# Norm sums, routing chain, identity products and the order of places in a mixture-of-experts step

### What is the reference?

```python
def _ln(x):
    xf = x.astype(F32)
    mu = jnp.mean(xf, -1, keepdims=True)
    var = jnp.mean(jnp.square(xf - mu), -1, keepdims=True)
    return (xf - mu) * lax.rsqrt(var + LN_EPS)
...
    x = layer_norm(ALPHA * x + g1 * mix, p['ln1_g'], p['ln1_b'])
    hf = modulate(x, sh2, sc2).reshape(B * T, D_MODEL)
    ff = hier_moe(hf, p['w_grp'], p['b_grp'], p['w_exp'], p['b_exp'],
                  p['we_gate'], p['we_up'], p['we_down']).reshape(B, T, D_MODEL)
    x = layer_norm(ALPHA * x + g2 * ff, p['ln2_g'], p['ln2_b'])
```

```python
    grp_logits = (h @ w_grp + b_grp).astype(F32)
    g_sel = jnp.argmax(grp_logits, axis=-1)
...
    top_v, top_i = lax.top_k(sel_logits, TOP_K)
    e_w = jax.nn.softmax(top_v, axis=-1) * g_w[:, None]
    e_id = g_sel[:, None] * EXP_PER_GROUP + top_i
...
        return (jax.nn.silu(xb @ we_gate[e]) * (xb @ we_up[e])) @ we_down[e]
```

### Which lines change?

It has four parts.

- Norms: the row sums come from the `accum_out` of the operations that write the rows; ScalarE squares the centred rows with a sum, and takes the root. Before, VectorE's `bn_stats` and `bn_aggr` read the rows once more.
- Routing: fewer VectorE operations. The mask of the groups is one sum with a broadcast; the tiles' running counts are a third operand of the count products; block and place come from one number by shift and mask; the table names the pair alone, and the row is worked out from it; the softmax weights move behind the plan.
- TensorE multiplies the identity by itself (128x128) at points where it waits, paced by VectorE's steps; it reads the block count and the first key before it waits for the first gather.
- The numbers of the places in a block are laid in steps of 8 instead of 1: partition 4a+b of each 32 holds place a+8b.

```diff
-            link(pool.iota(ii[:, 0:CAP], pattern=[[1, CAP]], base=0, channel_multiplier=0))
+            link(pool.iota(ii[:, 0:CAP].rearrange("p (a b) -> p a b", b=4), pattern=[[1, CAP // 4], [CAP // 4, 4]], base=0,
+                           channel_multiplier=0))
             link(pool.tensor_copy(place_no[:], ii[:, 0:CAP]))
...
+            def root_rows(x, r, n):
+
+                sc.wait_ge(rstd_q, n)
+                link(sc.activation(ps[0:r, 6:8, :], x.rearrange("t (h n) -> t h n", h=2), ACT.Square, bias=mv[0:r, 1:2],
+                                   accum_out=mv[0:r, 4:5]))
+                sc.activation(mv[0:r, 2:3], mv[0:r, 4:5], ACT.Sqrt, bias=eps[0:r, :], scale=1.0 / D).then_inc(rstd_a, 1)
+
             for p, i in enumerate(ORDER):
-                for k in range(2):
-                    sc.wait_ge(rstd_q, 2 + 2 * p + k + 1)
-                    sc.activation(mv[0:rows(i), 2:3], mv[0:rows(i), 1:2], ACT.Sqrt).then_inc(rstd_a, 1)
+                root_rows(lt[0:rows(i), :], rows(i), 3 + 2 * p)
+                root_rows(x_tok[0:rows(i), i, :], rows(i), 4 + 2 * p)
...
-            def layer_variance(x, r, ask):
-
-                link(v.bn_stats(stats[0:r, 0, :], x[:, 0:512]))
-                link(v.bn_stats(stats[0:r, 1, :], x[:, 512:1024]))
-                link(v.bn_aggr(mv[0:r, 0:2], stats[0:r].rearrange("p a b -> p (a b)")))
-                link(v.tensor_scalar_add(mv[0:r, 1:2], mv[0:r, 1:2], LN_EPS))
-                v.sem_inc(ask, 1)
+            def beat(now=True):
+
+                if now:
+                    beats.append(steps[0])
+
+            def ask_root(r):
+
+                link(v.tensor_scalar_mul(mv[0:r, 1:2], mv[0:r, 0:1], -1.0 / D))
+                v.sem_inc(rstd_q, 1)
...
-                link(v.scalar_tensor_tensor(u, x, ALPHA, u, ALU.mult, ALU.add))
-                layer_variance(u, r, rstd_q)
-                link(v.scalar_tensor_tensor(u, u, mv[0:r, 0:1], lnp[0:r, 0, :], ALU.subtract, ALU.mult))
-                layer_rstd(r, rstd_a)
-                link(v.scalar_tensor_tensor(x, u, mv[0:r, 3:4], lnp[0:r, 1, :], ALU.mult, ALU.add))
-                layer_variance(x, r, rstd_q)
-                link(v.scalar_tensor_tensor(u, x, mv[0:r, 0:1], modvec(2, i), ALU.subtract, ALU.mult))
-                layer_rstd(r, rstd_a)
                 if p >= 2:
                     v.wait_ge(hf_out[p % 2], 16 * (p // 2))
                     await_job(v, ("ht", ORDER[p - 2]))
+                w = hf[p % 2][0:r, :]
+                link(v.scalar_tensor_tensor(u, x, ALPHA, u, ALU.mult, ALU.add, accum_out=mv[0:r, 0:1]))
+                beat(p == 4)
+                ask_root(r)
+                link(v.scalar_tensor_tensor(w, u, mv[0:r, 1:2], lnp[0:r, 0, :], ALU.add, ALU.mult))
+                beat(p == 4)
+                layer_rstd(r, rstd_a)
+                link(v.scalar_tensor_tensor(x, w, mv[0:r, 3:4], lnp[0:r, 1, :], ALU.mult, ALU.add, accum_out=mv[0:r, 0:1]))
+                beat(p == 4)
+                ask_root(r)
+                link(v.scalar_tensor_tensor(u, x, mv[0:r, 1:2], modvec(2, i), ALU.add, ALU.mult))
+                beat(p == 4)
+                layer_rstd(r, rstd_a)
...
-            mlg = ml.rearrange("p t (g e) -> p t g e", g=NG)
-            for i in range(TILES):
-                gb = g_eq[:, i, :].unsqueeze(2).to_broadcast([P, NG, EPG])
-                link(v.tensor_tensor(mlg[:, i], EL[:, i], gb, ALU.mult))
-                link(v.tensor_scalar(e_eq[:, i, :].rearrange("p (g e) -> p g e", g=NG), gb, -1.0, BIG, ALU.add, ALU.mult))
-            link(v.tensor_tensor(ml[:], ml[:], e_eq[:], ALU.add))
+            link(v.tensor_scalar(g_low[:], g_eq[:], -1.0, BIG, ALU.add, ALU.mult))
+            link(v.tensor_tensor(ml.rearrange("p t (g e) -> p t g e", g=NG), EL,
+                                 g_low.unsqueeze(3).to_broadcast([P, TILES, NG, EPG]), ALU.add))
...
+            link(v.tensor_tensor(M[:], OH[:, :, 0, :], OH[:, :, 1, :], ALU.add))
+            v.sem_inc(m_ready, 1)
+            link(v.tensor_copy(earlier[:, 0, :], M[:, 0, :]))
+            for i in range(1, 4):
+                link(v.tensor_tensor(earlier[:, i, :], earlier[:, i - 1, :], M[:, i, :], ALU.add))
+            v.sem_inc(m_ready, 1)
...
-            for i in range(TILES):
-                link(v.tensor_tensor(before[:, i + 1, :], before[:, i, :], rk[:, 1, i, :], ALU.add))
-            link(v.tensor_tensor(rank[:], rk[:, 0], before[:, 0:TILES, :], ALU.add))
-            cb = before[:, TILES, :].unsqueeze(2).to_broadcast([P, NE, SPLITS])
-            link(v.tensor_tensor(many[:], cb, m64.unsqueeze(1).to_broadcast([P, NE, SPLITS]), ALU.is_gt))
-            link(v.tensor_reduce(cnt[:, 0, :], many[:], AX, ALU.add))
+            link(v.tensor_scalar_add(cnt_i[:], slot_banks(("rk", 0))[:, 1, 0:NE], float(CAP - 1)))
+            link(v.tensor_single_scalar(cnt_i[:], cnt_i[:], 5, ALU.logical_shift_right))
+            link(v.tensor_copy(cnt[:, 0, :], cnt_i[:]))
             link(v.tensor_tensor_scan(cnt[:, 1, :], ones[:, 0:NE], cnt[:, 0, :], 0.0, ALU.mult, ALU.add))
+            beat()
             link(v.tensor_tensor(cnt[:, 2, :], cnt[:, 1, :], cnt[:, 0, :], ALU.subtract))
-
-            for k in range(2):
-                link(v.tensor_tensor(prod[:, :, k, :], OH[:, :, k, :], rank[:], ALU.mult))
-            link(v.tensor_reduce(r1[:], prod[:], AX, ALU.add))
...
+            link(v.tensor_tensor(prod[:], OH[:], rank.unsqueeze(2).to_broadcast([P, TILES, 2, NE]), ALU.mult))
+            beat()
+            link(v.tensor_reduce(at[:], prod[:], AX, ALU.add))
+            link(v.tensor_copy(at_i[:], at[:]))
+            link(v.tensor_single_scalar(block_no[:], at_i[:], 5, ALU.logical_shift_right))
+            link(v.tensor_single_scalar(place[:], at_i[:], CAP - 1, ALU.bitwise_and))
+            beat()
...
-            for m in range(2):
-                link(v.tensor_tensor(named[:, :, :, m], block_oh[:], wide(names[:, m], NBLK), ALU.mult))
...
-                link(v.scalar_tensor_tensor(hits[:], value, limit, weight, ALU.is_le, ALU.mult))
-                link(v.tensor_reduce(into, hits[:], AX, ALU.add))
+                link(v.scalar_tensor_tensor(hits[:], value, limit, weight, ALU.is_le, ALU.mult, accum_out=into))
...
+            def idle_turns(job, count):
+
+                for _ in range(count):
+                    pe.matmul(slot_banks(job)[:, 1, 0:P], ident[:], ident[:], start=True, stop=True)
+
+            def turn_until(job, first, last, count):
+
+                for step in beats[first:last]:
+                    pe.wait_ge(dve_step, step)
+                    idle_turns(job, count)
+
             logits(3)
+            idle_turns(("lg", ORDER[3]), 4)
+            turn_until(("lg", ORDER[3]), 0, 4, 4)
             turn_hf(4)
+            idle_turns(("lg", ORDER[3]), 4)
             logits(4)
+            turn_until(("lg", ORDER[4]), 4, 9, 3)
...
+            pe.wait_ge(m_ready, 2)
+            pe.matmul(group[:, NE:5 * NE], ones[:], earlier.rearrange("p t e -> p (t e)"), start=False, stop=True,
+                      skip_group_check=True)
+            ins = pe.matmul(out[:, 1, 0:NE], ones[:], earlier[:, 3, :], start=False, stop=True)
             done(ins)
+            turn_until(("lg", ORDER[4]), 9, 13, 3)
...
-                    ins = pe.matmul(out[CAP * q:CAP * q + CAP, 0, 0:2 * NBLK], place_oh[0:r, n, :],
-                                    named[0:r, n].rearrange("p b c -> p (b c)"),
+                    ins = pe.matmul(out[CAP * q:CAP * q + CAP, 0, 0:NBLK], place_oh[0:r, n, :], named[0:r, n, :],
                                     start=(n == 0), stop=(n == 2 * TILES - 1))
...
+            idle_turns(("plan", 0), 8)
             pe.wait_ge(started, 1)
             pe.wait_ge(blocks_ready, 1)
-            pe.wait_ge(xg_in[0], 16)
-            transpose_rows(0)
             n = pe.value_load(plan[0:1, N_BLK:N_BLK + 1], min_val=0, max_val=NBLK)
...
             load_key(0, 0)
+            pe.wait_ge(xg_in[0], 16)
+            transpose_rows(0)
             two_blocks(0)
```

More of the change, by code:

```diff
@@ L58 @@
 RUN = 4
-SPLITS = 17
 OOB = 1 << 18
@@ L278, in build @@
         stats = keep(2, 6)
-        mv = keep(4)
+        mv = keep(5)
+        eps = keep(1)
+        q_no = keep(1)
         wpair = keep(TILES, 2)
@@ L303, in build @@
         j32 = rtmp(NE)
-        m64 = rtmp(SPLITS)
         g_eq = rtmp(TILES, NG)
@@ L312, in build @@
         rank = rtmp(TILES, NE)
-        before = rtmp(TILES + 1, NE)
+        earlier = rtmp(4, NE)
         cnt = rtmp(5, NE)
+        cnt_i = rtmp(NE).bitcast(I32)
         hits = rtmp(NE)
@@ L321, in build @@
         place_no = rtmp(CAP)
[L322 to L330, removed]
+        at = rtmp(TILES, 2)
+        at_i = rtmp(TILES, 2).bitcast(I32)
+        place = rtmp(TILES, 2).bitcast(I32)
+        block_no = rtmp(TILES, 2).bitcast(I32)
+        names = rtmp(TILES, 2)
+        prod = rtmp(TILES, 2, NE)
+        g_low = rtmp(TILES, NG)
+        row_i = rtmp(NBLK).bitcast(I32)
```

(119 more changed lines are left out.)

### What did one profiled run look like?

How to read it: one execution, slowest core, us unless ns; L and a number is a source line. 1 busy time by engine, 2 the same in 40 slices (tenths; PEclk the granted TensorE clock), 3 DMA queues, 4 the chain that set the end, 5 groups by cost and what they waited for, 6 DMA issues and landing times.

```text
span 1344.9 us, 22933 instructions
## 1 busy us (share of the span) xinstructions
PE 1077.4 (80%) x8654; PEld 736.8 (55%) x8655; DVE 352.8 (26%) x681; ACT 235.6 (18%) x436; POOL 136.1 (10%) x250
## 2 busy tenths in 40 slices
PE   5899989999999999999999256878886655565752
PEld 2787878645667888888745233545553332232420
DVE  3326260061454110010287630101110000000018
ACT  2356381230212300000010000111110000000010
POOL 0100000000000010000000022323332111112200
PEclk9999999999999999999999568989997777777876
DMA  9743531212444211511331756999999999999731
GB/s 367 230 174 140 188 126 63 86 40 102 156 154 156 95 68 63 203 63 65 125 146 52 308 188 242 390 422 416 421 423 424 426 422 424 425 424 423 321 133 64
DMA packets 70237, 307.83 MB, mean 229 GB/s; under 512 B 8974, under 2 KB 17727, under 8 KB 52100
## 3 DMA queue, kind: packets, MB, share of 16 engines
q1 hardware_dynamic: 64778, 296.08, 55.8%
q0 software_dynamic: 5296, 10.70, 2.3%
q10 hardware_dynamic: 108, 0.26, 0.1%
HBM read 295.60 MB, written 15.54 MB: 231 GB/s over the span
## 4 chain that ended last, share of the span: by engine, by line
PE 62%; DMA 19%; DVE 7%; issue 5%; SPq 4%; ACT 2%; DVEq 0%; ACTq 0%; POOLq 0%; POOL 0%
PE ps L1595 32%; DMA mem<-in_we_up 17%; PE ps L1903 10%; PE ps L1912 4%; PE ps L1728 4%; PE ps L1856 3%; SPq L504 1%; PE ps L1752 1%; PE ps L1895 1%; SPq L518 1%; DMA mem<-in_state_gla 1%; PE ps L1962 1%; DMA mem<-in_w_mod 1%; PE ps L1773 1%; PE ps L1770 1%
## 5 line engine op out<-in xcount | busy, mean ns | idle before, releaser
L1595 PE MATMUL ps<-mem 128*128 128x260 f32 (+1 forms) x2080 | 467.7, 385 | 7.9 <-ACTq L903 3.8
L1595 PEld LDWEIGHTS ps<-mem 128*128 128x128 f32 (+1 forms) x2080 | 390.2, 189 | 80.8 <-issue 14.8
L1903 PE MATMUL ps<-mem 128*32 128x256 f32 x3008 | 217.4, 452 | 143.1 <-DMA mem<-in_we_up 109.2
L1903 PEld LDWEIGHTS ps<-mem 128*32 128x32 f32 x3008 | 126.7, 129 | 218.0 <-issue 189.9
L1517 DVE TENSOR_TENSOR mem<-mem,ps 64x256 f32<-64x256 f32 x47 | 19.9, 423 | 387.7 <-ACT mem L1044 387.7
L1912 PE MATMUL ps<-mem 128*32 128x256 f32 x1504 | 92.6, 387 | 7.6 <-issue 7.1
L776 POOL DMA_INDIRECT pair_scratch<-mem x47 | 47.8, 1017 | 342.2 <-DVE mem L1510 333.1
L1044 ACT ACTIVATE mem<-ps 64x256 f32<-64x256 f32 x47 | 17.6, 375 | 346.6 <-PE ps L1903 346.6
L1912 PEld LDWEIGHTS ps<-mem 128*32 128x32 f32 x1504 | 44.9, 111 | 40.8 <-issue 17.3
L1856 PE MATMUL ps<-mem 128*128 128x512 f32 x128 | 56.8, 598 | 1.7 <-DVEq L1368 1.7
L1728 PE MATMUL ps<-mem 128*128 128x512 f32 x128 | 56.2, 600 | 0.0
(11 more groups left out here) (301 smaller groups left out, 821.4 us busy)
## 6 DMA issues: line engine op xcount, KB each, us to landing
mem<-in_we_gate SPq DMA_DIRECT2D x32, 2048.0 KB, 26.7
mem<-in_we_up SPq DMA_DIRECT2D x32, 2048.0 KB, 31.6
mem<-in_we_down SPq DMA_DIRECT2D x32, 2048.0 KB, 27.0
mem<-in_w_in SPq DMA_DIRECT2D x14, 2048.0 KB, 8.7
mem<-in_w_mod SPq DMA_DIRECT2D x8, 2048.0 KB, 8.3
mem<-in_w_mod SPq DMA_DIRECT2D x8, 1024.0 KB, 18.5
out<-mem SPq DMA_DIRECT2D x13, 512.0 KB, 5.3
mem<-v_scratch SPq DMA_DIRECT2D x8, 512.0 KB, 4.4
```

The source lines that it names most:

```text
L1595: ins = pe.matmul(out[0:m, h, 0:HALF], w[:, k, col:col + m], src[:, k, h * HALF:(h + 1) * HALF], start=(k == 0), stop=(k == KD - 1))
L1903: ins = pe.matmul(ps[CAP * q:CAP * q + CAP, 2 + j, 0:QD], xT[j][:, k, :], w[:, k, (q % 2) * QD:(q % 2 + 1) * QD], start=(k == 0), stop=(k ...
```

### How long did it take before?

| | us |
|---|---|
| median of 3 runs | 1346.59 (1346.39 to 1348.87) |
| span of the profiled execution, first to last instruction | 1344.9 |
| TensorE busy | 1077.4 (80%) |
| VectorE busy | 352.8 (26%) |
| ScalarE busy | 235.6 (18%) |
| GpSimd busy | 136.1 (10%) |
| DMA, mean over the span | 229 GB/s |

### Faster or slower?

Faster: a run takes 1.7% less time than it did.

The changed kernel took 1325.1 us (median of 4 runs, 1322.23 to 1325.5) against 1346.49 us (median of 4 runs, 1346.34 to 1348.87). The ratio is 0.9827, with a 95% interval from 0.9813 to 0.984. The forecast of 1328 us, from 1318 to 1337, held.

What follows compares the result with a forecast made beforehand. The weight stream was taken as the limit from about 850 us, so gains lay before it. Chain 13.8 us, clock 4 and spread places 1 summed to 18.8 us saved, predicting 1328 us, between 1318 and 1337.

Steps and rivals of the forecast that it cites:

- time at the start comes off the end: Expert stage: load still due is fixed, so each microsecond the first expert products start before 791.11 us shortens the end.
- The sum of the chain: Last tile's norms through routing to the first gather: shorter steps, without the clock, save 13.8 us.
- 2.6 us for the norms: Last tile's two norms: row sums come with running operations, ScalarE's square shows only partly; about 1.3 us each saved.
- 2.7 from the first maximum to the count products: Routing, a 9.1 us stretch: one broadcast sum replaces ten masks and the weights are put off; about 2.7 us saved.
- 1.0 for the counts: Routing, after the count products: the counts come back about 1.0 us sooner.
- 4.8 from the counts to the table: Routing, from the counts to the table: of 10.3 us about 5.5 stay, saving 4.8 us.
- 1.7 for the table and the plan: Table products, 3.99 us: half the columns, but VectorE's plan then ends last; 1.7 us saved.
- 1.0 for reading registers early: Ahead of the gather: reading registers before it gives about 1.0 us.
- The clock: TensorE at 0.56 clock from 760 to 790 us: identity products may keep it higher; 4 of about 7 us counted.
- the first gate products could fall from 6.08 to 3.7 us: First gate products of the experts: a higher TensorE clock could cut them from 6.08 to 3.7 us.
- a more even load of the transfers: Transfers: spreading a block's places may level them; 1 us counted.
- The slower side: Full weight stream: spread rows lengthen every gather and store, outweighing the shorter chain; about 1352 us, slower by over 0.2%: 0.04.

### Why was the prediction right, and which term was off?

The main cause of the gain is the shorter path from the last tile's norms to the first products of the experts: it went from 54.6 to 38.6 us, 16.0 us less. With the new routing chain alone (old norms, places and no identity products) it was 44.8 us, so the routing brings 9.9 us of it; with all but the identity products it was 41.9 us, so the new norms bring 2.8 us and the identity products the last 3.3 us. Put back alone, the old norms made the path 2.6 us longer.

**What the limit is, and that time at the start comes off the end.** The forecast held that the weight stream limits the stage of the experts, so that an earlier start comes off the end one to one. That is what the traces show: from the first long wait for weights to the last landing the DMA engines are taken but for the last few us (mean share 1.00 and 1.01, 420 and 422 GB/s; of the page's slices from 900 us on the first shows 416 GB/s, the next nine 421 to 426), and the 16.0 us are not given back in any later stretch.

**The sum of the chain.** The forecast had 2.6 us for the norms, 2.7 from the first maximum to the count products, 1.0 for the counts, 4.8 from the counts to the table, 1.7 for the table and the plan, 1.0 for reading registers early: 13.8 us, without the clock. Without the identity products, that is at the low clock, the path is 54.6 - 41.9 = 12.7 us shorter, and the terms are 2.8, 2.8, -0.1, 4.8, 1.3 and 1.2 us (with rounding). So the sum was about 1 us too large, and the terms that were too large are the counts and the table with the plan: from the count products to the use of the counts it took 2.8 us before and 2.9 us with the new routing at the low clock. With the identity products the same terms are 2.8, 2.0, 1.1, 4.8, 1.5 and 1.4 us in the traces, and the last transposes and logits ahead of the first maximum give the 2.4 us that are left of the 16.0.

**The clock.** The forecast counted 4 of about 7 us for the identity products. Without them the changed kernel took 1329.53 us, against 1325.1 us with them (in another comparison), and its path to the first gate products was 3.3 us longer. They give 2.5 us in the last transposes and logits, 1.3 in the counts and 0.4 behind the table, and cost 0.9 ahead of the count products: these were free to start at 760.91 us and started at 761.88, behind identity products that had kept TensorE busy since 757.39 us. In the routing TensorE's granted clock is 0.50 without them, which is 1.2 GHz, and 0.76 to 1.00 with them. Without them it fell from 1.00 to 0.57 between 744 and 748 us; TensorE's products had ended at 743.4, and it stood idle for 6.67 us while VectorE worked. Multiplying the identity filled that. The Trainium skill (TensorE: Matmul & The Clock Gate, section Part 1: The HAM clock gate) says that the throttled clock is the default and activity releases it. The trace agrees, with 0.50 while TensorE waited and 1.00 from 769.0 to 772.4 us, behind a run of such products. What did not come was the full speed of the first blocks: the forecast thought the first gate products could fall from 6.08 to 3.7 us, and they took 5.38 us; without the identity products 5.76. The next block took 5.35 us with them and 5.34 without. The stretch from the first gate products to the first long wait lasted 59.3 to 61.9 us in the four kernels with identity products and 61.8 to 62.6 us in the four without. The means are about 2 us apart, but the ranges touch, and single blocks differ from run to run (in one kernel without these products the first gate products took 5.17 us); that these 2 us come from the clock is likely and not shown.

**The places in a block: the mis-sized term.** The forecast counted 1 us for a more even load of the transfers; it is about 4 us. Put alone into the kernel before, the new order of the places took it from 1347.72 to 1342.57 us (ratio 0.9946, interval 0.9924 to 0.9967). From the first long wait for weights to the last landing the kernels with the old order needed 418.3, 418.6 and 419.1 us, those with the new order 412.9, 414.4, 414.4 and 415.9 us, and the one whose order spreads neighbours but leaves the empty places in the upper half 416.4 us. Taking the new order back out of the changed kernel cost 4.8 us in this stretch, though only 1.9 us between the medians (1326.98 and 1325.1 us, from two comparisons). The error lay in how the profile was read: a DMA share of 1.01 between 1100 and 1250 us is the mean of all engines, and says nothing of how evenly they end. The view of the last 65 us does: in slices of about 1.6 us the busy share of the kernel before falls through 8, 7, 5, 4, 3, 2 and 2 tenths to none, that of the changed one through 5 tenths alone. All eight traces divide this way: with the old order the share falls over six or seven slices, with the new one over one or two, with the half-spread one over four. In the last 15 us before the last landing the kernel before moved 329 GB/s, and with the new order alone it moved 423; up to there the rates are alike, 423 and 422, so the nearly empty packets themselves slow nothing that shows.

A block is filled from place 0, and its last places often stay empty (1,040 pairs in 47 blocks of 32), so partitions with high places move less. The packets show this: the queue that moves the gathers and scatters has the same number of packets (5296) and of bytes (10.70 MB) with each order, but 8974 packets of the whole run have under 512 bytes with the old order, 8230 with the new one and 8670 with the half-spread one. The difference is packets of gathers and scatters whose places are all empty. By the Trainium skill (DMA: Bandwidth & Descriptors, section The descriptor swizzle) the partitions of a transfer to 128 partitions are dealt to the engines in fours, 0 to 3 with 32 to 35 to the first, 28 to 31 with 60 to 63 to the eighth, and the upper half of the partitions in the same way to the other eight. If that holds for these gathers and scatters, steps of 1 leave the late engines with less to move, and steps of 8 give each engine early and late places. The trace does not name the engines, so the assignment itself is not shown here. That the half-spread order lies between the two in small packets and in the slope of the end agrees with it, and speaks against the rival that distance between neighbouring rows is what helps.

**The slower side.** The forecast's way to a slower end, that spread rows lengthen each gather and store, did not come about: alone in the kernel before, the spread order shortened the stream by 3.9 us. From issue to landing a gather took 6.6 us in the median in the changed kernel and 6.8 with the old order put back, a scatter 6.3 and 6.7.

**The account.** 9.9 us routing, 3.3 identity products, 2.8 norms, 2.7 in the first blocks, 4.0 in the stream and 1.6 behind it make 24.2 us (with rounding); the profiled execution's last tile began 2.8 us later by scatter, which leaves the 21.4 us between the spans. The forecast's sum was 18.8 us, so that the measured time came out within 3 us of it is in part luck: the scatter hid some of what the sum had missed. The 1.6 us behind the last landing were not taken apart: that stretch lay between 70.6 and 73.1 us in all eight traces, and no run here ties it to a part of the change.

### What carries over to other kernels?

Where a stream of transfers is the limit, look for what delays its start, and count the short dependent operations there at their full length: an engine that is busy for 25% of the span can still set 16 us of the end. A mean DMA share near 1 does not say that all engines carry the same load: look at how the stream ends, and if it fades out over many us, deal the rows so that full and empty places mix. Where filler work keeps an engine's clock up, keep it short enough not to stand in front of the work that the chain waits for: here it cost 0.9 us of the 4.2 that it gave. When a run scatters by some us ahead of the change, compare stretches between events of the trace, not only the totals.

### What the chip showed that was not expected

- An order of rows within a block, with the same bytes and the same number of packets on the queue that moves them (5296), changed how many of the packets are nearly empty (8974 against 8230 under 512 bytes) and the length of a 418 us stream by about 4 us.
- Products that nobody reads raised the granted clock during the routing from 0.50 to between 0.76 and 1.00, and shortened the useful products behind them (logits from 3.63 to 1.97 us).
- A row sum taken along by an operation that writes the rows anyway costs one short read of the accumulator, 0.08 us on VectorE and 0.19 us on ScalarE (ScalarE's square of 128x1024 itself took 1.12 us), in the changed kernel's timeline:

```profile
742.26 0.08 DVE L1383 DVE_READ_ACCUMULATOR mem<-mem 128x1 f32 x1
...
742.62 1.12 ACT L1011 ACTIVATE ps<-mem 128x1024 f32<-128x1024 f32 x1 [1.42 <-DVEq L1097]
...
743.68 0.19 ACT L1011 ACTIVATION_READ_ACCUMULATOR ps<-mem 128x1 f32 x1
```
